# High and low weights side by side as one stationary tile in the key and step projections of a two-block transformer

### What is the reference?

```python
proj = jnp.einsum('bsd,de->bse', h, w_in[l])          # h: 256 x 2048, w_in[l]: 2048 x 6208
q_a, k_a, v_a, z_a, c_q, c_kv, k_r, z_b = jnp.split(proj, split_points, axis=-1)
...
k_rope = _apply_rope(k_r, cos, sin)                    # k_r: 256 x 64, DEPTH = 2 layers
...
proj = jnp.einsum('bsd,de->bse', u, w_in)
z, xbc, dt_raw, q, k, v = jnp.split(proj, IN_SPLITS, axis=-1)
...
dt = jax.nn.softplus(dt_raw.astype(f32) + dt_bias.astype(f32))   # dt_raw: 256 x 32
```

### Which lines change?

In the key and step units the high and the low weights of one tile of rows are written beside one another into `w_hi` (high in columns 0 to n-1, low in columns n to 2n-1), and the pair is one stationary tile of 2n columns. It is multiplied with the high activations and with the low activations: two products for each tile of rows where there were three. The upper n partitions of the result then hold the part of the high weights, the lower n that of the low weights (which now also gets low weights by low activations). VectorE scales all 2n partitions. The transpose that follows becomes a product with a matrix made of two identities one above the other (`pair_kr`, `pair_dt`), which adds the two halves as it turns them; VectorE makes that matrix by adding two blocks of the identity.

```diff
--- before.py
+++ after.py
@@ -344,17 +344,26 @@
 
             return [tok[:, t, 2048 + UNIT * i:2048 + UNIT * (i + 1)] for t in range(T)]
 
+        def side_by_side(s, n):
+
+            return w_hi[:, s, :].rearrange("p (k i n) -> p k i n", i=2, n=n)
+
         vec_rows = bass.AP(tensor=vec_dram.tensor, offset=vec_dram.offset, ap=[[0, P], [512, DH], [1, 512]])
 
         skew = bass.AP(tensor=bias_dram.tensor, offset=bias_dram.offset + P - 1,
                        ap=[[DH * 512 - 1, P], [512, DH], [1, S]])
 
 
+        pair_kr, pair_dt = cut(13 * 1024 + 512, ROPE), cut(16448, SH)
+
+
         size, landed_at, slot_sum = [CHUNK] * N_CHUNKS, [0] * N_CHUNKS, [0] * RING
+
+        narrow = {}
         for key, (_, c0, n) in UNITS.items():
             for c in range(c0, c0 + n):
                 if key[0] in ("kr", "dt"):
-                    size[c] = CHUNK // 2
+                    size[c], narrow[c] = CHUNK // 2, {"kr": ROPE, "dt": SH}[key[0]]
                 slot_sum[c % RING] += 32
                 landed_at[c] = slot_sum[c % RING]
 
@@ -529,11 +538,10 @@
                     pe.wait_ge(split, c0 + j + 1)
                     for kk in range(kc):
                         k = j * kc + kk
-                        wh, wl = w_hi[:, s, kk * n:(kk + 1) * n], w_lo[:, s, kk * n:(kk + 1) * n]
-                        o = bank(key, 0)[0:n, 0:S]
-                        pe.matmul(o, wh, a[:, tiles[k], 0, :], start=k == 0, stop=False)
-                        pe.matmul(o, wh, a[:, tiles[k], 1, :], start=False, stop=False)
-                        ins = pe.matmul(o, wl, a[:, tiles[k], 0, :], start=False, stop=k == chunks * kc - 1)
+                        w = w_hi[:, s, 2 * kk * n:2 * (kk + 1) * n]
+                        o = bank(key, 0)[0:2 * n, 0:S]
+                        pe.matmul(o, w, a[:, tiles[k], 0, :], start=k == 0, stop=False)
+                        ins = pe.matmul(o, w, a[:, tiles[k], 1, :], start=False, stop=k == chunks * kc - 1)
                     ins.then_inc(used, 1)
                     hook(j)
 
@@ -672,8 +680,8 @@
                     pe.wait_ge(evac_v, OUT_V["kr", l])
                     pe.wait_ge(maxed, head_no("diff", l, 3))
                     for t in range(T):
-                        ins = pe.transpose(pa[:, 0, t * ROPE:(t + 1) * ROPE],
-                                           kr_f[0:ROPE, t * P:(t + 1) * P], ident[0:ROPE, 0:ROPE])
+                        ins = pe.matmul(pa[:, 0, t * ROPE:(t + 1) * ROPE], kr_f[:, t * P:(t + 1) * P], pair_kr,
+                                        start=True, stop=True)
                     ins.then_inc(kr_turned, 1)
 
                 def rope_k_turn():
@@ -851,8 +859,8 @@
                 pe.wait_ge(evac_v, OUT_V["dt",])
                 pe.wait_ge(finished, 48)
                 for t in range(T):
-                    ins = pe.transpose(pa[:, 3, t * SH:(t + 1) * SH], dt_f[0:SH, t * P:(t + 1) * P],
-                                       ident[0:SH, 0:SH])
+                    ins = pe.matmul(pa[:, 3, t * SH:(t + 1) * SH], dt_f[0:2 * SH, t * P:(t + 1) * P],
+                                    pair_dt[0:2 * SH, :], start=True, stop=True)
                 ins.then_inc(dt_turned, 1)
 
             def turn_x(i):
@@ -1006,7 +1014,12 @@
                 act.wait_ge(landed[s], landed_at[c])
                 if c >= RING:
                     act.wait_ge(used, c - RING + 1)
-                act.copy(w_hi[:, s, 0:size[c]], raw[:, s, 0:size[c]]).then_inc(rounded, 1)
+                if c in narrow:
+                    n = narrow[c]
+                    act.copy(side_by_side(s, n)[:, :, 0, :],
+                             raw[:, s, 0:size[c]].rearrange("p (k n) -> p k n", n=n)).then_inc(rounded, 1)
+                else:
+                    act.copy(w_hi[:, s, 0:size[c]], raw[:, s, 0:size[c]]).then_inc(rounded, 1)
 
             def unit(key, evac, hook=no_hook, late=False, pre=no_hook):
 
@@ -1488,8 +1501,14 @@
                     return
                 s = c % RING
                 dve.wait_ge(rounded, c + 1)
-                dve.tensor_tensor(w_lo[:, s, 0:size[c]], raw[:, s, 0:size[c]],
-                                  w_hi[:, s, 0:size[c]].bitcast(F32), ALU.subtract).then_inc(split, 1)
+                if c in narrow:
+                    n = narrow[c]
+                    hi_lo = side_by_side(s, n)
+                    dve.tensor_tensor(hi_lo[:, :, 1, :], raw[:, s, 0:size[c]].rearrange("p (k n) -> p k n", n=n),
+                                      hi_lo[:, :, 0, :].bitcast(F32), ALU.subtract).then_inc(split, 1)
+                else:
+                    dve.tensor_tensor(w_lo[:, s, 0:size[c]], raw[:, s, 0:size[c]],
+                                      w_hi[:, s, 0:size[c]].bitcast(F32), ALU.subtract).then_inc(split, 1)
 
             def unit(key, evac, hook=no_hook, late=False, pre=no_hook):
                 _, c0, chunks = UNITS[key]
@@ -1700,8 +1719,8 @@
                                                       ALU.mult))
 
                 def kr_out(key):
-                    dve.tensor_tensor(kr_f[0:ROPE, :], bank(key, 0)[0:ROPE, 0:S], scales[0:ROPE, :],
-                                      ALU.mult).then_inc(evac_v, 1)
+                    dve.tensor_tensor(pair_kr, ident[:, 0:ROPE], ident[:, ROPE:2 * ROPE], ALU.add)
+                    dve.tensor_tensor(kr_f, bank(key, 0)[:, 0:S], scales, ALU.mult).then_inc(evac_v, 1)
 
                 def rotate(t, src, dst, heads):
 
@@ -1937,8 +1956,9 @@
 
 
             def dt_out(key):
-                dve.tensor_tensor(dt_f[0:SH, :], bank(key, 0)[0:SH, 0:S], scales[0:SH, :],
-                                  ALU.mult).then_inc(evac_v, 1)
+                m = 2 * SH
+                dve.tensor_tensor(pair_dt[0:m, :], ident[0:m, 0:SH], ident[0:m, SH:m], ALU.add)
+                dve.tensor_tensor(dt_f[0:m, :], bank(key, 0)[0:m, 0:S], scales[0:m, :], ALU.mult).then_inc(evac_v, 1)
 
             n_dt = 0
```

### Where does the old version spend its time?

How to read it: one execution, slowest core, us unless ns; L and a number is a source line. 1 busy time by engine, 2 the same in 40 slices (tenths; PEclk the granted TensorE clock), 3 DMA queues, 4 the chain that set the end, 5 groups by cost and what they waited for, 6 DMA issues and landing times.

```text
span 2428.5 us, 32551 instructions
## 1 busy us (share of the span) xinstructions
PE 2397.0 (99%) x13026; PEld 2062.5 (85%) x13026; DVE 1519.7 (63%) x2237; ACT 1169.2 (48%) x1722; POOL 69.8 (3%) x93
## 2 busy tenths in 40 slices
PE   8999999999999999999999999999999999999997
PEld 6888888888888888888889999887888888888886
DVE  5555776655567666554556778765765665666657
ACT  4444564544456454444444446854544444444443
POOL 0000000000000000000000002310000000000000
PEclk9999999999999999999999999999999999999999
DMA  8666554666655466666555666555566666665664
GB/s 261 201 196 182 156 154 133 178 189 192 192 155 149 141 188 183 191 190 192 164 147 157 179 181 185 176 184 184 167 199 189 190 191 191 190 190 184 194 190 136
DMA packets 254354, 436.67 MB, mean 180 GB/s; under 512 B 28387, under 2 KB 53475, under 8 KB 253692
## 3 DMA queue, kind: packets, MB, share of 16 engines
q1 hardware_dynamic: 250080, 420.86, 58.3%
q0 software_dynamic: 2288, 10.94, 1.3%
q10 hardware_dynamic: 1836, 2.80, 0.3%
HBM read 432.40 MB, written 4.24 MB: 180 GB/s over the span
## 4 chain that ended last, share of the span: by engine, by line
PE 96%; DVE 2%; ACT 1%; DMA 1%; issue 0%; SPq 0%; POOL 0%; ACTq 0%; DVEq 0%
PE ps L496 19%; PE ps L517 17%; PE ps L519 17%; PE ps L518 17%; PE ps L498 10%; PE ps L473 3%; PE ps L475 3%; PE ps L474 3%; PE ps L548 1%; PE ps L566 1%; DMA raw<-in_w_in 1%; PE ps L653 0%; PE ps L654 0%; PE ps L574 0%; ACT w_hi L1009 0%
## 5 line engine op out<-in xcount | busy, mean ns | idle before, releaser
L1491 DVE TENSOR_TENSOR w_lo<-raw,w_hi 128x1024 fp32r<-128x1024 f32 (+1 forms) x801 | 978.2, 1223 | 836.9 <-ACT w_hi L1009 836.3
L1009 ACT CAST w_hi<-raw 128x1024 fp32r<-128x1024 f32 (+1 forms) x801 | 835.9, 1046 | 1045.6 <-PE ps L519 510.6
L517 PE MATMUL ps<-w_hi,a 128*128 128x512 f32 x1840 | 732.8, 398 | 0.0
L496 PE MATMUL ps<-a,w_hi 128*128 128x512 f32 x2048 | 726.3, 399 | 4.4 <-DVE a L1546 4.2
L519 PE MATMUL ps<-w_hi,a 128*128 128x512 f32 x1840 | 717.7, 390 | 0.0
L518 PE MATMUL ps<-w_lo,a 128*128 128x512 f32 x1840 | 716.7, 390 | 0.0
L498 PE MATMUL ps<-a,w_lo 128*128 128x256 f32 x2048 | 576.0, 281 | 0.0
L496 PEld LDWEIGHTS ps<-a,w_hi 128*128 128x128 f32 x2048 | 386.3, 189 | 98.5 <-DVE a L1546 5.8
L519 PEld LDWEIGHTS ps<-w_hi,a 128*128 128x128 f32 x1840 | 345.3, 188 | 73.7
L517 PEld LDWEIGHTS ps<-w_hi,a 128*128 128x128 f32 x1840 | 345.7, 188 | 72.9 <-issue 4.0
L518 PEld LDWEIGHTS ps<-w_lo,a 128*128 128x128 f32 x1840 | 345.9, 188 | 68.4
(11 more groups left out here) (217 smaller groups left out, 1397.3 us busy)
## 6 DMA issues: line engine op xcount, KB each, us to landing
raw<-in_w_in SPq DMA_DIRECT2D x384, 512.0 KB
raw<-in_w_out SPq DMA_DIRECT2D x128, 512.0 KB
raw<-in_w_up SPq DMA_DIRECT2D x128, 512.0 KB
raw<-in_w_down SPq DMA_DIRECT2D x128, 512.0 KB
raw<-in_w_ukv SPq DMA_DIRECT2D x32, 256.0 KB
raw<-in_w_uq SPq DMA_DIRECT2D x24, 256.0 KB
arena<-sums_scratch POOLq DMA_DIRECT2D x16, 256.0 KB, 4.3
arena<-in_rows_c POOLq DMA_DIRECT2D x3, 1024.0 KB, 5.9
```

What stands on the lines that cost most here:

```text
L496: pe.matmul(bank(key, f), wh, a[:, tiles[k], :, :].rearrange("p i s -> p (i s)"), start=k == 0, stop=False, skip_group_check=True)
L517: pe.matmul(o, ah, wh, start=k == 0, stop=False)
L1009: act.copy(w_hi[:, s, 0:size[c]], raw[:, s, 0:size[c]]).then_inc(rounded, 1)
L1491: dve.tensor_tensor(w_lo[:, s, 0:size[c]], raw[:, s, 0:size[c]], w_hi[:, s, 0:size[c]].bitcast(F32), ALU.subtract).then_inc(split, 1)
```

### What were the times without the change?

| quantity | value |
|---|---|
| median of 3 runs | 2430.6 us (2430.24 to 2431.83) |
| profiled execution | 2430.03 us, its span 2428.5 us |
| TensorE products busy | 2397.0 us (99%), 13026 instructions |
| TensorE weight loads busy | 2062.5 us (85%) |
| VectorE busy | 1519.7 us (63%) |
| ScalarE busy | 1169.2 us (48%) |
| GpSimd busy | 69.8 us (3%) |
| granted TensorE clock | 0.996 |
| key units start at | 242.4 us and about 686 us |
| step unit starts at | 1288.3 us |

### What was expected?

The prediction took TensorE, with 96% of the chain of waits, to bound the kernel where the change acts. Its terms summed as -3.3 - 1.8 + 0.7 + 0.1 = -4.3 us, giving 2426.3 us, range 2424.6 to 2428.4.

### Did it help?

About level: a run takes 0.2% less time than it did.

| quantity | before | after |
|---|---|---|
| median of 14 runs each | 2430.6 us (2428.91 to 2431.83) | 2425.69 us (2424.08 to 2426.96) |
| ratio, 95% interval | | 0.998 (0.9973 to 0.9987) |
| profiled execution, its span | 2430.03 us, 2428.5 us | 2426.26 us, 2424.7 us |
| TensorE products | 13026 | 12984 |

The change takes 4.9 us, 0.20% (0.13 to 0.27% by the interval). TensorE has 42 instructions fewer: 48 products less in the units, six more in the turns.

The account below looks back on a forecast made before the run.

Parts of the forecast that it names:

- 48 products fewer come off the end: Key and step units: 96 products become 64 and 48 become 32; TensorE time taken there comes off nearly one for one.
- The products of the key: Key units: a chunk goes from 24 x 0.114 = 2.73 us to 16 x 0.120 = 1.92 us; four chunks, -3.3 us.
- The products of the steps: Step unit: 16 fewer products, 0.114 us each before and after with the new 64-column tile; -1.8 us.
- The turns: Three turns become true float32 products, each about two more instructions of 0.11 us; +0.7 us in all, an estimate.
- weight loads are issued well ahead: On TensorE at the changed places: weight loads come early and TensorE never waits for them; no time was added.
- The wait for the first head: First head's weights done at 244.08 us, wanted by TensorE at 244.3 us; almost all slack goes, 0.1 us allowed.
- The way to the other side: Half-speed rounding and splitting into interleaved columns, TensorE waiting behind shorter units: saving and more given back, 2432 us; slower 0.04.

### Why was the prediction right, and which term was off?

The prediction was 2426.3 us with 2424.6 to 2428.4 us as its range; the kernel took 2425.69 us. The saving of 4.9 us is 0.20%, on the very border between "faster by over 0.2%" (given 0.35) and "within 0.2%" (given 0.61), and its interval of 0.13 to 0.27% lies on both sides. The prediction said that TensorE bounds the kernel at the changed units, that 48 products fewer come off the end, and that the turns give a little back.

**The main cause.** TensorE does 48 narrow products fewer (32 in the two key units, 16 in the step unit), and it is the engine that the end waits for: 96% of the chain that ended last is TensorE's, before and after. With a third product put back into the narrow units and all else of the change left in place, the kernel took 2431.8 us, 6.1 us more than the changed kernel and 1.3 us more than the kernel before on the same chip (2430.46 us). So the side-by-side layout, the lack of a separate low tile and the new turns bring no gain of their own. With the change made in one place only, the key units gave 2.8 us and the step unit 1.5 us of the whole 4.9 us.

**The products of the key, said -3.3 us.** The step: 24 products of a chunk at 0.114 us become 16 at 0.120 us. Right, and the trace shows 0.82 + 0.97 + 0.82 + 0.83 = 3.4 us over the four chunks. The paired tile of 128 columns runs at one product in 0.120 us, and 16 of them last 1.91 us where 24 lasted 2.73 us. The 0.97 us come from a chunk which before the change ran with 64 columns at 0.120 us each and not at 0.114 us.

**The products of the steps, said -1.8 us.** The step: 48 products become 32 at the same 0.114 us. Right: the lead over the kernel before grows from 3.50 to 5.32 us over the unit, 1.82 us. In the changed kernel the new tile of 64 columns is no dearer than that of 32. This holds with some luck: with the change in the step unit alone the same products started 0.120 us apart, and the unit brought 1.62 us.

**The turns, said +0.7 us.** This is the term that was mis-sized: the trace shows nothing at the two key turns and 0.33 us at the step turn. The step counted instructions, two transposes against four for two true float32 products, at 0.11 us each, and left out what a stationary tile of fewer than 128 rows costs between tiles of 128 rows. Before, the key's transposes used a tile of 64 rows. No weight load ran for 0.17 us before that of this tile, and it began only with its product (269.85 us). So the prediction's sentence that weight loads are issued well ahead and TensorE never waits for them was already wrong at this turn of the kernel before. The new turn uses 128 rows, its load runs under the product ahead, and the time so won pays for the two added instructions: 0.58 us around the turn before and after. With the key's turn put back as transposes it was 0.57 us again, with the idle 0.17 us back too. The steps' turn went from 32 rows to 64, so it kept the hold and got the instructions: its first product starts 0.21 us behind the product ahead in both, and 0.44 us around the turn became 0.77 us. With that turn widened to 128 rows, zeros in the added part, the first product followed after 0.12 us and the same four instructions took 0.49 us. That a short tile costs in this way is shown by these runs; how the engine does it is not. The Trainium skill, "TensorEngine Tiling (Array Packing)", section Key Properties, says that a change of the tiling mode drains TensorE. By that rule each tile of fewer rows among full ones pays at both ends, and both the gap of 0.21 us ahead of the short tile and the full tile's load that begins only with its product behind it (1292.08 us) agree with it.

**The wait for the first head, allowed 0.1 us.** TensorE reaches the first attention head 0.8 us earlier, and the prediction feared that the head's weights, made on VectorE, would not be done. The wait did not come. The weights of the head are done at 244.02 us and TensorE's turn starts at 244.30 us, 0.28 us later, where it had 1.09 us before. The allowance erred on the safe side.

**The way to the other side.** Rounding and splitting into interleaved columns could have run at half speed, and the shorter units could have made TensorE wait, for 2432 us. Not so. Rounding a narrow chunk takes 619 ns in ScalarE with the columns written side by side and took 619 ns when written in one run; VectorE's part takes 688 ns against 689 ns (means of the five narrow chunks). The three additions of identity halves, which make the matrices of the turns, cost 0.22, 0.22 and 0.19 us on VectorE, which is busy for 63% of the span and off the path there. TensorE's products follow without a gap through the key and step units.

**The sum.** -3.4 - 1.8 + 0.3 = -4.9 us, against -4.3 us forecast: the whole of the miss of 0.6 us is the turns (0.4 us), the wait that did not come (0.1 us) and the key chunk that ran slower before (0.1 us).

**What the profile alone would have misled about.** The one profiled execution of the changed kernel ends only 3.8 us ahead; it had led by 5.0 us and lost 1.2 us between 1690 and 1750 us. There its granted clock was lower (0.83 from 1690 to 1720 us, 0.89 in the kernel before). The kernel changed in the key units alone kept its lead across the same stretch (2.51 and 2.49 us), the one with the whole saving and the turns put back as transposes kept 5.44 and 5.42 us, and the medians of 14 runs each differ by 4.9 us. A microsecond there is the spread of single executions: the kernel changed in the key units alone lost 1.2 us between 490 and 555 us, in unchanged code.

### What carries over to other kernels?

Where a split-precision product has a narrow stationary side, put the high and the low weights beside one another in one tile and let a turn or product that is needed anyway add the halves: the third product is gone, and the wider tile costs next to nothing, since a tile of 128 columns here costs 0.120 us for 256 moving columns and one of 32 or 64 costs 0.113 to 0.120 us. Price the steps by the spacing of the starts, not by durations (0.28 us for each of these products) and not by the count of instructions alone. Where a small product stands among full ones, look at the rows of its stationary tile too: padded with zeros to 128 rows it can be faster than a short one, as with the four instructions of the step turn.

### What did the runs show of the hardware?

- A product with a stationary tile of 64 columns and 256 moving columns has two spacings, 0.113 and 0.120 us, in one kernel and between kernels that differ elsewhere: the second key chunk of the kernel before ran at 0.120 us from 245.62 us on, its first chunk at 0.114 us; the step products of 64 columns ran at 0.113 us with the whole change and at 0.120 us with the third product kept and with the step unit changed alone. With 128 columns most are at 0.120 us (555 of 640 behind the convolution's first product in the kernel before), some at 0.116 to 0.119 us. The alternating products of 512 and 256 moving columns between 495 and 550 us took 0.347 us a pair in the kernels before and after and 0.353 us in those with the key units changed alone and with the third product kept, at a granted clock of 1.00 and without idle time; over that stretch it makes 1.2 us. What picks between the two stays open.
- A short stationary tile between full ones, with four instructions in both cases: 0.77 us with 64 rows and 0.49 us with 128 rows. Fewer columns alone bring no such hold: behind the last product of 32 columns in the step unit of the kernel before (1293.75 us) the first one of 128 columns starts after the usual 0.12 us.
- The weight load goes by the columns of the tile and little by its rows: in the narrow units a median of 108, 134 and 192 ns for 32, 64 and 128 columns of the rounded format over 128 rows, and 187 ns for 64 rows by 128 columns of float32. The Trainium skill, "TensorE: Matmul & The Clock Gate", section LDWEIGHTS, says that it is the columns and not the rows that count; the trace agrees. In the narrow units and in the turns of 128 rows these loads begin under the product ahead.
